# Expert tiles spread over all positions, and a third of the expert weights loaded as f32 into the ring

### What does this kernel compute?

```python
h = rmsnorm(x, norm_mix_g[l])
proj = h @ w_in[l]
...
y_a = dilated_attention_mixer(q, k, v) @ w_attn_out[l]
y_b = short_conv_mixer(bg, cg, xin, conv_w[l]) @ w_conv_out[l]
gates = jax.nn.sigmoid(gate_logits + b_gate[l]).reshape(B, S, N_BRANCHES, D)
x = x + (gates[:, :, 0] * y_a + gates[:, :, 1] * y_b) @ w_out[l]
h2 = rmsnorm(x, norm_ffn_g[l])
x = x + hierarchical_moe(h2, ...)
return rmsnorm(x, norm_final_g)
...
# hierarchical_moe: combine has two nonzeros per token
for e in range(N_EXPERTS):
    hid = jax.nn.silu(t @ w1[e]) * (t @ w3[e])
    out = out + combine[:, e:e + 1] * (hid @ w2[e])
```

### Which lines change?

The bf16 copy in DRAM holds only w1 and w3 of each expert (`WAHEAD` of `WROW` columns): 64 casts instead of 96, at other places. w2 is loaded from the f32 input into the same ring slot by `ring_cast` on GpSimd's queue, with a semaphore of its own, `b_ringd`, on which `m_down` waits. Tile k stands at position int(k * 95 / tiles + 0.25), and a position without a tile of its own keeps the expert of the last one. Six token tiles and six result tiles are held in place of four of each.

```diff
-        wb_d = nc.dram_tensor("w_bf", [NE, 128, WROW], BF16).ap()
+        wb_d = nc.dram_tensor("w_bf", [NE, 128, WAHEAD], BF16).ap()
...
-                ex, j = divmod(pc[0], 3)
+                ex, j = divmod(pc[0], 2)
...
-                if it % 2 == 1:
+                if it % 3 == 2:
                     precast(1)
...
                 for tb in range(4):
-                    if tb == 1 or (tb == 3 and dcol < 4):
-                        precast(1)
...
-        NXG = 4
+        NXG = 6
...
+        def ring_regs(e, pre, j):
+            return (S.reg(e, pre + "_e", tab_i[j:j + 1, 0:1], NE - 1), S.reg(e, pre + "_s", tab_i[j:j + 1, 2:3], (RING - 1) * WB, 1024),
+                    S.reg(e, pre + "_c", tab_i[j:j + 1, 3:4], 1))
+
         def ring_load(j):
...
-            S.dma("sp", lambda e: e.dma_start(out=Late(lambda: ring_at(regs["ld"][1], 0, WROW)),
+            S.dma("sp", lambda e: e.dma_start(out=Late(lambda: ring_at(regs["ld"][1], 0, WAHEAD)),
...
+        def ring_cast(j):
+            def go(e):
+                regs["dl"] = ring_regs(e, "dl", j)
+            S.run("pool", go, reads=[b_tab])
+            S.dma("pool", lambda e: e.dma_start(out=Late(lambda: ring_at(regs["dl"][1], WAHEAD, WROW - WAHEAD)),
+                                                in_=Late(lambda: wexp_d[bass.ds(regs["dl"][0], 1)][:, :, WAHEAD:].rearrange("a p n -> p (a n)")),
+                                                cond=Late(lambda: regs["dl"][2])),
+                  writes=[b_ringd[j % RING]], sembuf=b_ringd[j % RING])
...
-        dv(lambda e: e.tensor_scalar(out=ge, in0=ends, scalar1=pcol, scalar2=None, op0=ALU.is_le))
-        dv(lambda e: e.tensor_scalar(out=gm1, in0=ends, scalar1=1.0, scalar2=pcol, op0=ALU.add, op1=ALU.is_le))
+        dv(lambda e: e.reciprocal(out=spr[:, 0:1], in_=epx[cur][:, 15 + NE:16 + NE]))
+        dv(lambda e: e.tensor_scalar(out=spr[:, 1:2], in0=spr[:, 0:1], scalar1=NSLOT_T / 128.0, scalar2=None, op0=ALU.mult))
+        dv(lambda e: e.tensor_scalar(out=spr[:, 0:1], in0=spr[:, 0:1], scalar1=float(NSLOT_T), scalar2=None, op0=ALU.mult))
+        dv(lambda e: e.tensor_scalar(out=Ji, in0=iota[:, 0:NTK], scalar1=spr[:, 0:1], scalar2=0.25, op0=ALU.mult, op1=ALU.add))
+        dv(lambda e: e.tensor_copy(out=Jf, in_=Ji))
+        for i, pc_ in ((0, pcol), (1, rc[:, 308:309])):
+            dv(lambda e, pc_=pc_: e.tensor_scalar(out=Jc, in0=Jf, scalar1=pc_, scalar2=None, op0=ALU.is_le))
+            dv(lambda e, i=i: e.tensor_reduce(out=kk2[:, i:i + 1], in_=Jc, axis=AX.X, op=ALU.add))
+        dv(lambda e: e.tensor_scalar(out=ge, in0=ends, scalar1=kk2[:, 0:1], scalar2=None, op0=ALU.is_lt))
+        dv(lambda e: e.tensor_scalar(out=gm1, in0=ends, scalar1=kk2[:, 1:2], scalar2=None, op0=ALU.is_lt))
...
+        dv(lambda e: e.tensor_tensor(out=ek[:, 3:4], in0=ek[:, 3:4], in1=rc[:, 309:310], op=ALU.max))
...
         for j in range(NEARLY):
             ring_load(j)
+            ring_cast(j)
...
-        dv(lambda e: e.tensor_scalar(out=hi_b, in0=hi_f, scalar1=1.0 / 128.0, scalar2=None, op0=ALU.mult))
+        dv(lambda e: e.tensor_scalar(out=Jt, in0=hi_f, scalar1=spr[:, 1:2], scalar2=0.25, op0=ALU.mult, op1=ALU.add))
+        dv(lambda e: e.tensor_copy(out=hi_b, in_=Jt))
...
-        for j in range(3):
+        for j in range(NXG - 1):
             gather(j)
...
-        NYS = 4
-        ys = [view(o2 + 8 * KB + i * 4 * KB, [128, D], F32) for i in range(NYS)]
+        NYS = 6
+        ys = [view(o * KB, [128, D], F32) for o in (152, 156, 160, 164, 174, 178)]
...
-                     reads=[b_hT2[j % 2], b_ring[j % RING]], writes=[pb[bk]])
+                     reads=[b_hT2[j % 2], b_ringd[j % RING]], writes=[pb[bk]])
...
+        for j in range(NEARLY, RING):
+            ring_load(j)
         for j in range(NEARLY, RING - 1):
-            ring_load(j)
+            ring_cast(j)
...
         for j in range(NJ + 1):
-            if j + 3 < NJ:
-                gather(j + 3)
+            if j + NXG - 1 < NJ:
+                gather(j + NXG - 1)
             if j < NJ:
                 m_A(j)
             if j >= 1:
                 m_hT(j - 1)
             if j < NJ:
                 m_B(j)
+            if j + RING < NJ:
+                ring_load(j + RING)
             if j + 1 < NJ:
                 m_xT(j + 1)
             if j >= 1:
                 m_down(j - 1)
             if j + RING - 1 < NJ:
-                ring_load(j + RING - 1)
+                ring_cast(j + RING - 1)
```

More of the change, by code:

```diff
@@ L35 @@
 WROW = 12288
-RC = 128 + 128 + 32 + 4 + 8 + 1 + 5 + 2
+RC = 128 + 128 + 32 + 4 + 8 + 1 + 5 + 2 + 2
+WAHEAD = 8192
 def sl_(start, step, n=128):
@@ L339, in precast @@
         def precast(n):
-            if pc[0] >= 3 * NE:
+            if pc[0] >= 2 * NE:
                 return
             S._wait("pool", (S.esem["pe"], S.ecnt["pe"]))
-            while n > 0 and pc[0] < 3 * NE:
-                ex, j = divmod(pc[0], 3)
+            while n > 0 and pc[0] < 2 * NE:
+                ex, j = divmod(pc[0], 2)
                 pc[0] += 1
@@ L922, in build_nc @@
             p4_router(NT_OWN - 1)
-        assert pc[0] == 3 * NE
+        assert pc[0] == 2 * NE, pc[0]
         KEEP = 196 * KB
@@ L958, in build_nc @@
         ek = rv([128, 4])
+        spr = rv([128, 2])
+        Jf = rv([128, NTK])
+        Ji = rv([128, NTK], I32)
+        Jc = rv([128, NTK])
+        kk2 = rv([128, 2])
+        Jt = rv([128, 2, T], I32)
         cmp6 = rv([128, 5])
@@ L970, in build_nc @@
         regs = {}
+        b_ringd = [Buf("ringd%d" % i, bar=False) for i in range(RING)]
+        def ring_regs(e, pre, j):
+            return (S.reg(e, pre + "_e", tab_i[j:j + 1, 0:1], NE - 1), S.reg(e, pre + "_s", tab_i[j:j + 1, 2:3], (RING - 1) * WB, 1024),
+                    S.reg(e, pre + "_c", tab_i[j:j + 1, 3:4], 1))
         def ring_load(j):
             def go(e):
-                regs["ld"] = (S.reg(e, "ld_e", tab_i[j:j + 1, 0:1], NE - 1), S.reg(e, "ld_s", tab_i[j:j + 1, 2:3], (RING - 1) * WB, 1024),
-                              S.reg(e, "ld_c", tab_i[j:j + 1, 3:4], 1) if j > 0 else None)
+                regs["ld"] = ring_regs(e, "ld", j)
             S.run("sp", go, reads=[b_tab])
-            S.dma("sp", lambda e: e.dma_start(out=Late(lambda: ring_at(regs["ld"][1], 0, WROW)),
+            S.dma("sp", lambda e: e.dma_start(out=Late(lambda: ring_at(regs["ld"][1], 0, WAHEAD)),
                                               in_=Late(lambda: wb_d[bass.ds(regs["ld"][0], 1)].rearrange("a p n -> p (a n)")),
@@ L1280, in route_consts @@
     rc[:, 307] = 2 * a + 1
+    rc[:, 308] = a - 1
+    rc[:, 309] = a == 0
     return rc
```

### What does the profiler show before the change?

The page is one execution under the profiler, slowest core; times in us unless marked ns, Lnnn a source line. Parts: engine busy times, 40 slices in busy tenths (PEclk is TensorE's granted clock), DMA queues, the critical chain, the costliest instruction groups (busy, mean ns, idle before and its releaser), DMA issues.

```text
span 2476.4 us, 38732 instructions; the slowest of 8 cores (2445.3 to 2476.4 us)
## 1 busy us (share of the span) xinstructions
PE 1923.5 (78%) x11674; PEld 1011.4 (41%) x11833; DVE 1161.1 (47%) x1564; ACT 703.3 (28%) x1131; POOL 390.0 (16%) x603
## 2 busy tenths in 40 slices
PE   2689999768999789999887999177998999993000
PEld 2356464333444356474333445143444444441000
DVE  4554446443335453635652336733333333443565
ACT  5443233003325442322202224221222222221111
POOL 3100000011101100000011101022332333331111
PEclk9999978889999799986998999599999999997555
DMA  8499958999946699946999967368887788404998
GB/s 219 127 115 116 114 79 111 121 124 149 139 79 225 223 112 111 120 76 104 121 123 135 120 90 263 153 225 294 286 299 260 262 300 309 166 2 136 324 326 307
DMA packets 89941, 431.29 MB, mean 174 GB/s; under 512 B 19337, under 2 KB 23689, under 8 KB 68624
## 3 DMA queue, kind: packets, MB, share of 16 engines
q0 software_dynamic: 48848, 186.81, 49.2%
q1 hardware_dynamic: 40896, 241.99, 29.3%
HBM read 692.81 MB, written 192.41 MB: 357 GB/s over the span
## 4 chain that ended last, share of the span: by engine, by line
PE 65%; DMA 20%; DVE 6%; issue 5%; ACT 2%; SPq 1%; POOL 1%; DVEq 0%; ACTq 0%; POOLq 0%
PE bank L169 47%; PE bank L160 18%; DMA arena<-z_rows 7%; DVE arena L169 6%; DMA arena<-w_conv_in 5%; DMA arena<-xn_rows,arena 4%; DMA arena<-x 2%; DMA arena<-w_gate 2%; ACT arena L169 2%; SPq L169 1%; DMA x_rows<-arena 1%; DVEq L151 0%; POOL arena L169 0%; POOL z_rows L160 0%; DMA z_rows<-arena 0%
## 5 line engine op out<-in xcount | busy, mean ns | idle before, releaser
L169 PE MATMUL bank<-arena 128*128 128x512 bf16 (+4 forms) x7034 | 1269.0, 340 | 156.6 <-DVE arena L169 51.6
L169 PEld LDWEIGHTS bank<-arena 128*128 128x128 bf16 (+1 forms) x7128 | 650.4, 109 | 764.1 <-issue 276.7
L169 DVE TENSOR_TENSOR arena<-arena,bank 128x512 f32<-128x512 f32 (+2 forms) x407 | 290.3, 717 | 702.8 <-PE bank L160 321.2
L160 PE MATMUL bank<-arena 128*128 x2216 | 535.2, 382 | 30.3 <-issue 21.1
L160 PEld LDWEIGHTS bank<-arena 128*128 128x128 bf16 x2280 | 216.2, 98 | 271.2 <-issue 78.1
L169 ACT COPY arena<-bank 128x512 f32<-128x512 f32 (+2 forms) x251 | 141.0, 562 | 479.4 <-PE bank L169 239.0
L169 PE MATMUL bank<-ident_bf,arena 128*128 128x128 bf16 x1780 | 158.1, 236 | 125.4 <-DVE arena L169 47.7
L169 ACT ACTIVATE arena<-arena 128x1024 bf16<-128x1024 f32 (+3 forms) x162 | 143.6, 905 | 354.4 <-DVE arena L169 302.1
L169 DVE TENSOR_TENSOR arena<-bank,arena 128x512 f32<-128x512 f32 x258 | 171.6, 685 | 95.8 <-PE bank L169 56.0
L169 POOL DMA_DIRECT2D w_bf<-w_experts x96 | 50.8, 529 | 1016.3 <-PE bank L169 999.5
L169 PEld LDWEIGHTS bank<-ident_bf,arena 128*128 128x128 bf16 x1780 | 131.6, 106 | 187.3 <-issue 139.3
(11 more groups left out here) (49 smaller groups left out, 667.0 us busy)
## 6 DMA issues: line engine op xcount, KB each, us to landing
arena<-w_bf SPq DMA_DIRECT2D x95, 3072.0 KB
w_bf<-w_experts POOLq DMA_DIRECT2D x96, 1024.0 KB, 20.6
arena<-x SPq DMA_DIRECT2D x80, 512.0 KB, 7.0
arena<-z_rows SPq DMA_DIRECT2D x32, 1024.0 KB, 20.6
x_rows<-arena SPq DMA_DIRECT2D x32, 512.0 KB, 5.3
arena<-x_rows SPq DMA_DIRECT2D x32, 512.0 KB, 17.6
out<-arena SPq DMA_DIRECT2D x32, 512.0 KB, 16.5
arena<-w_qkv POOLq DMA_DIRECT2D x18, 512.0 KB, 21.5
```

The source lines that it names most:

```text
L160: ins = getattr(e, name)(*a, **{x: (v.fn() if x in late else v) for x, v in k.items()})
L169: ins = getattr(e, name)(*a, **k)
```

### How fast was the old version?

| | us |
|---|---|
| median of 3 runs | 2489.25 |
| lowest and highest run | 2472.0, 2674.57 |
| the profiled execution | 2477.92 |
| its span (slowest core) | 2476.4 |
| its fastest core's span | 2445.3 |
| TensorE busy | 1923.5 (78%) |
| VectorE busy | 1161.1 (47%) |
| GpSimd's queue, share of the 16 DMA engines' time | 49.2% for 186.81 MB |
| hardware queue, share of the 16 DMA engines' time | 29.3% for 241.99 MB |

### Did it help?

Faster: a run takes 2.6% less time than it did.

The changed kernel takes 2406.99 us (median of 4 runs, 2405.12 to 2409.85), the kernel before 2480.62 us in the runs beside it. The ratio is 0.9738, 95% interval 0.9703 to 0.9774: 2.6% faster.

The account below looks back on a forecast made before the run. TensorE was taken as mostly the limit, held up early by GpSimd's queue, with the DMA engines nearly full in the expert stage. 2478 - 40 (early) - 5 (expert stage) + 3 (routing) = 2436 us, 8 times in 10 between 2392 and 2490.

Parts of the forecast that it names:

- The early term: First 1500 us: of 64 us that TensorE waits for w_gate and w_conv_in, 40 us come back; the attention's backlog stays.
- 139 us of DMA time per unit: Convolution and merge: 16 casts fewer per unit, each 1.05 MB at 8.3 us per MB, free 139 us.
- The routing term: Routing: some ten small VectorE operations more, +3 us.
- The prediction's -5 us: Expert stage: DMA engines nearly full, TensorE waiting now and then, against what spreading and deeper gathers win; net -5 us.
- some 21 us won back: Expert stage: spreading the tiles and the deeper gathers can win back the missing 21 us or so.
- 618 us of transfers in 610 us: Expert stage: w2 casts 278 us, bf16 weights 201 us, gathers and scatters 139 us, in some 610 us.
- The strongest way to the other side: Casts keep 8.3 us per MB, engines reach 90%; expert stage 635 to 685 us, early gain 25 us, kernel 2506 us.

### Why was the prediction right, and where its terms were off?

**The outcome and its main cause.** The kernel became 2.6% faster, 2407 us, inside the predicted range of 2392 to 2490 us and 29 us below the point of 2436 us. Four fifths of the gain lie ahead of the expert stage: the second unit ends 60 us earlier. The cause is that four casts per unit are gone from the convolution stage. Two kernels that up to this point differ only in them, 12 or 8 casts in the convolution with 12 in the merge in both, end the second unit at 1552.0 and 1492.5 us. In the stretch from 400 to 560 us GpSimd's queue kept the DMA engines 99.8% busy before and 66.5% after, w_conv_in landed 28.1 us and 12.5 us after its issue, and TensorE's waits for w_gate and w_conv_in, two of the mixer weights, went from 63.7 us to none on the slowest core (54 to 66 us and 0 to 4.8 us over all eight).

**The early term: right in its mechanism, too small.** TensorE waited 64 us for mixer weights that stood behind casts. The prediction expected 40 of these 64 us back, since it supposed that the attention's backlog stays and that the gain comes from convolution and merge together. Nearly all came back, 60 us. The backlog did stay, but only for the first 40 us of the convolution, and TensorE waited for no weight there. After that the queue emptied between the casts, and the waits went away. The 12 casts per unit taken out of the merge counted for nothing: put back, they moved the end of the second unit by 1.7 us, although the DMA engines were 74% instead of 24% busy there. Of the 139 us of DMA time per unit that the prediction summed, only the quarter in the convolution, four casts at 8.7 us, stood in TensorE's way, and that part came back almost one to one, 7.4 us for each cast.

Not all of the time that came back is the wait itself. From 390 us to the last store of the second unit, the kernel with all casts ahead and the new spacing takes 1167 us on its slowest core and the changed one 1108 us. The waits for the two weights fall by 62 us, those for VectorE rise by 11 us, and TensorE is busy for 8.5 us less for the same work. The granted clock is 0.92 in the one and 0.93 in the other, so a small part of the gain may be a higher clock while TensorE works without gaps; no run separates that.

**The routing term: right.** Some ten small VectorE operations for +3 us; measured 3.3 us.

**The expert stage: right in sign, and the price of the cast was too high.** The prediction's -5 us were two terms: some 21 us won back by the spreading and the deeper gathers, and so some 16 us lost because the dearer loads fill the DMA engines. The first was right: on the kernel before, both together bring the stage from 633.0 to 610.2 us, 23 us. The second was too large: the f32 loads take it to 615.9 us, 6 us. The prediction charged the f32 load of w2 with 8.3 us of DMA time per MB that lands, taken mostly from casts that go from DRAM to DRAM in a saturated stretch, and came to 618 us of transfers in 610 us. In the stage itself it is less. This is the DMA view of the changed kernel from 1600 to 2150 us (queue: packets, MB, share):

```profile
q0 software_dynamic: 23905, 77.17, 57.9%
q1 hardware_dynamic: 4143, 60.28, 32.6%
```

GpSimd's queue takes 57.9% of 550 us, 318 us. What follows is an estimate, since the page does not split the queue. Some 46 MB of it are gathers and scatters (87 of 95 positions of 50 MB) at 2.8 us per MB as before, 127 us; the other 31 MB are the casts, 191 us or 6.2 us per MB. So the transfers need 201 + 139 + 33.5 x 6.2 = 548 us, nine tenths of the stage. TensorE's waits for tokens fell from 21.0 to 4.6 us and the stage from 633.0 to 615.9 us, -17 us in place of the -5 us forecast.

**The strongest way to the other side** was that the DMA engines can't keep up in the expert stage and that it grows to 685 us. It doesn't happen, and the spreading is the reason. With the tiles dense and all else kept, the stage took 682.5 us and the kernel 2483.53 us, no better than before (ratio 1.002). The DMA engines are then full for 450 us and idle at the end, gathers land after 27.3 us in place of 13.0, and TensorE waits 75.8 us for them. Spreading did not make the kernel before faster by much (4.8 us on top of the deeper buffers); it paid for the f32 loads. What shortened the stage are the six token and result tiles, with gathers issued five positions ahead: on the kernel before they alone bring it from 633.0 to 615.0 us.

The Trainium skill, "DMA: Bandwidth & Descriptors", section "SWDGE vs HWDGE vs iDMA", says that a DMA that changes the type can only be issued from GpSimd. The trace agrees as far as it goes: the 64 casts ahead, the 95 issues for w2, the mixer weights, the gathers and the scatters all stand on GpSimd's queue, and no run tried another. So a cast moved to another stage shares that queue with whatever TensorE waits for there.

### What carries over to other kernels?

A prefetch in the background cost nothing here where its queue emptied between two needed loads. Look at the landing time of the needed load and at the queue's share stage by stage, and thin out the stage where the share stands at 100% and a needed load waits behind it. Both matter: from 900 to 1000 us, in the attention stage, the queue stood at 99.2% before and 98.0% after, and TensorE waited for no weight there. Casts in a stage with room, as the merge at 74% busy, cost nothing. When transfers are needed only in the first part of a stage of fixed length, spread them over all of it before making them dearer. And issue small gathers further ahead before touching the large loads that delay them.

### What did the runs show of the hardware?

**The same bytes cost less DMA time once the engines are not saturated.** From 400 to 560 us both kernels moved about 20 MB at some 125 GB/s (20.14 MB before in all, 20.00 MB after), but with engines 99.8% busy before and 71% after. The times to landing halved with it, 21.3 to 9.9 us for a 1 MB cast. Casts from DRAM to DRAM alone show it as well. In the kernel before, from 250 to 330 us with the queue full, and from 330 to 390 us, where each cast finds it empty:

```profile
q0 software_dynamic: 1303, 9.11, 99.3%
...
q0 software_dynamic: 495, 3.43, 31.3%
```

That is 8.7 and 5.5 us per MB that lands; over the 8 cores 8.7 to 8.9 and 5.5 to 6.8 us. So the 8.3 us per MB read in a saturated stretch was a price under load, and a price taken from a full queue overstates what the transfer costs in a stage with room. For casts into SBUF this does not show: by the same estimate as above, the kernel with dense tiles pays 6.1 us per MB with the engines full (66.99 MB in 63.9% of 450 us, of them 57 gathers and 58 scatters) and the changed kernel 6.2 us at 90%. Between 90% and full the load makes no difference there, so against casts within DRAM the lower price goes with where the bytes land.

**Estimates of the memory traffic in full stretches.** A cast within DRAM reads four bytes and writes two for each two that land, so the 115 GB/s landed from 250 to 330 us would be 345 GB/s of memory traffic. In the expert stage with dense tiles, 118.83 MB land in 450 us; with some 30 MB more for the f32 side of the casts that would be about 330 GB/s. The Trainium skill, "DMA: Bandwidth & Descriptors", section "Specifications", gives about 358 GB/s as the limit of one core. Both estimates lie just below it, but whether memory or the engines set the pace was not separated.

**The HBM row of the profile page can't settle this.** It does not follow the bytes that were moved:

```profile
HBM read 692.81 MB, written 192.41 MB: 357 GB/s over the span
...
HBM read 725.31 MB, written 158.86 MB: 368 GB/s over the span
```

The first is the kernel before, the second the changed one. If only the loads of the 32 experts counted, the changed kernel would read some 34 MB less. It reads 32.5 MB more, which is what comes out when each of the 95 positions counts its full load, executed or not: 95 x 3.146 + 96 x 2.097 = 500.2 MB before and 95 x 4.194 + 64 x 2.097 = 532.7 MB after. The queue's own row shows that they were not all executed: 95 loads of 3.146 MB would be 299 MB, and the hardware queue moved 241.99 MB in the whole kernel.
